# A mixture-of-experts decoder step: TensorE takes the experts by pairs

## The chip, the cores and the metric

The kernel runs on one core of a Trainium2 chip. The metric is the device time of one execution in microseconds (us). TensorE (PE) multiplies matrices, with its weight loads shown apart as PEld; VectorE is DVE, ScalarE is ACT, GpSimd is POOL, and SyncE (SP) issues transfers. DMA engines move data between HBM and the on-chip memory. Semaphores tie the engines together: an engine's instructions run in the order in which they are written, and a wait holds back all that is written behind it on that engine.

## The reference

One decoder layer over 520 tokens (512 of a prompt and 8 samples), model width 1024, all in float32. A convolution group and a recurrent group are mixed, and then comes the mixture of experts, where the change lies. Cut to that part:

```python
x = layer_norm(ALPHA * x + h)
scores = sigmoid(x @ router_w)                 # 64 experts, top 8 of 4 groups
# for each token t and each of its 8 experts e, with gate weight g:
hb = silu(x[t] @ exp_gate[e]) * (x[t] @ exp_up[e])     # 1024 -> 256
routed[t] += (hb @ exp_down[e]) * g                    # 256 -> 1024
shared = (silu(x @ sh_gate) * (x @ sh_up)) @ sh_down
x = layer_norm(ALPHA * x + shared + routed)
```

Each expert has three weight matrices of 1 MB (gate, up, down), 3 MB in all, and 64 experts make 192 MB. Every expert's weights are read once from HBM.

## The kernel before

The kernel does the projections, the recurrence and the router first. The last stage with the experts is one function, `experts` (line 2224), with a function for every engine. An expert is a `Job(q)`, q from 0 to 63, and each is run for a list of up to 96 tokens (`CAP`). Experts with more tokens are served afterwards by `each_job`, if there are any.

For one expert:

- **POOL** gathers the rows of the listed tokens from HBM with three indirect transfers (`gather`, line 965) into one of four places of `x_pieces`, and later adds the expert's result rows into HBM with one indirect transfer (`add_rows`, line 2442). Even experts add into `scr_f[0]`, odd ones into `scr_f[1]`; an add waits for the one before it of the same parity.
- **DVE** turns the gathered rows so that TensorE can use them (`turn_pieces`, line 2372), into one of two places of `x_list_t`. It multiplies the activated gate by up (`gate_mul`, lines 2403 and 2405), and scales the second half of the result (`weigh_dve`, line 2433). It also makes the lists: `build_in_group` (line 910), `read_group` (lines 930 to 934) once in four experts, `place_pieces` (line 943) and `place_weights` (lines 952, 954).
- **TensorE** does `gate_up` (line 2387, 64 matmuls in the source, 128 in the profile) and `down` (line 2415, 4 in the source, 8 in the profile), and once in four experts `make_group` (line 921), which picks the lists of four later experts.
- **ACT** does the sigmoid (`gate_act`, line 2396) and scales the first half of the result (`weigh_act`, line 2425).
- **SP** loads the weights. There are six slots (`SLOTS`), and the order of the issues is written out: gate q, up q, down q-1. Gate and up of expert q wait until `gate_up` of expert q-6 is over; down of expert q-1 waits until `down` of expert q-7 is over (lines 2447 to 2455).

The results of `gate_up` lie in one of two buffers of PSUM (`pgu`), those of `down` in a single one with two halves (`pyl`): a half of `down(q)` waits until the same half of expert q-1 has been scaled (`y_act` for the first half, `y_dve` for the second).

TensorE's order before is `gate_up(q+1)`, then `down(q)`, for q from 0 to 63, with `gate_up(0)` in front. At the very end the last `gate_up` is cut in two: the gate half of expert 63, `down(62)`, the up half of 63, `down(63)`. The closing part then needs the adds of experts 61 and 62: SP reads `scr_f[1]` back after the add of expert 61 (line 2470) and `scr_f[0]` after the add of expert 62 (line 2477). The result of expert 63 is not added in HBM but by a matmul (line 2541). DVE joins the two (line 2663), TensorE sums them (line 2548), and the last layer norm follows.

POOL's order before: wait until `gate_up(q+1)` is over, add the rows of expert q-1, gather for expert q+4. The last four adds have no such wait.

Of the kernel before, what the change touches and what calls it, by code (L numbers as in the profile page):

```python
# [43 lines left out]
E = 64  # L44
# [9 lines left out]
GROUP = 4  # L54
# [2169 lines left out]
def experts(nc, m, ctx_out, work):  # L2224
# [32 lines left out]
    AHEAD = NB  # L2257
    COUNT_AT = 9
# [116 lines left out]
    def gate_up(pe, job, parts=(0, 1)):  # L2375
# [4 lines left out]
        for part in parts:  # L2380
# [9 lines left out]
        if 1 in parts:  # L2390
            last.then_inc(gu_done, 1)
# [93 lines left out]
    def tensor(pe):  # L2485
        pe.wait_ge(m.f_taken, 2 * 2)
        gate_up(pe, Job(0))
        for q in range(E):
            if q + 1 < E:
                gate_up(pe, Job(q + 1), (0, 1) if q + 2 < E else (0,))  # L2490
            if q > 0 and q % GROUP == 0 and q + GROUP < E:
                make_group(nc, m, pe, q // GROUP + 1, pl)
            if q == 0:
                pe.wait_ge(m.sample_moved, 2)
                pe.wait_ge(m.f_taken, 2 * 3)
            down(pe, Job(q))
            if q == 0:
                make_group(nc, m, pe, 1, pl)
            if q + 2 == E:
                gate_up(pe, Job(q + 1), (1,))  # L2500
# [69 lines left out]
    def vector(dve):  # L2570
# [25 lines left out]
        gate_mul(dve, Job(0))  # L2596
        for q in range(E):
            if q % GROUP != 0 and q + AHEAD < E:
                place_pieces(nc, m, dve, Job(q + AHEAD))
                place_weights(nc, m, dve, ch, Job(q + AHEAD))  # L2600
            if q + 2 < E:
                turn_pieces(dve, Job(q + 2))
            if q == 0:
                for later in range(GROUP, 2 * GROUP):
                    build_in_group(nc, m, dve, later)
            if q + 2 < E:
                gate_mul(dve, Job(q + 1))
            if q > 0 and q % GROUP == 0 and q + AHEAD < E:
                read_group(nc, m, dve, ch, q // GROUP + 1, pl)
                place_pieces(nc, m, dve, Job(q + AHEAD))  # L2610
            if q == 0:
                for i in range(NT):
                    dve.wait_ge(m.f_stored[i], 16)
            if q == LAST - 2:
                dve.wait_ge(tokens_ready, 1)
                nc.vector.tensor_scalar(of_last, of_last, row_weight[0:CAP, Job(LAST).l, 0:1], None, ALU.is_equal).then_inc(of_last_ready, 1)
            weigh_dve(dve, Job(q))
            if q == 0:
                read_group(nc, m, dve, ch, 1, pl)
                place_pieces(nc, m, dve, Job(AHEAD))  # L2620
            if q % GROUP == 0 and q + AHEAD < E:
                place_weights(nc, m, dve, ch, Job(q + AHEAD))
            if q + 2 * GROUP < E:
                build_in_group(nc, m, dve, q + 2 * GROUP)
            if COUNT_AT <= q < COUNT_AT + 4:
                count_jobs(q - COUNT_AT)
# [370 lines left out]
```

## Time and profile before

| what | value |
|---|---|
| median of 3 runs | 1085.68 us (1081.99 to 1089.48) |
| the profiled execution, its own time | 1092.21 us |
| its span | 1090.5 us |
| TensorE matmuls busy | 1035.1 us, 95% |
| weight loads busy | 749.5 us, 69% |
| VectorE busy | 709.9 us, 65% |
| GpSimd busy | 329.1 us, 30% |
| ScalarE busy | 227.7 us, 21% |
| bytes moved by DMA | 282.74 MB |

The span is the time from the first to the last instruction in the profile; what lies around it is 1.7 us. The profiled execution is 6.5 us longer than the median, and longer than each of the three timed runs.

### The profile page before, as it was taken

What the parts mean: (1) busy time and instruction counts of PE and PEld (TensorE: products, weight loads), DVE (VectorE), ACT (ScalarE), POOL (GpSimd) and SP (SyncE); (2) the same over time, 40 slices, a digit from 0 to 9 for tenths busy, and PEclk for the clock granted to TensorE, in tenths of its full rate; (3) what the DMA queues carried; (4) which work ended last, traced back from release to release, by engine and by line L of the source; (5) the groups of instructions that cost most, each with busy time, mean ns of one, the idle gap of its engine ahead of it and who ended that gap; (6) DMA issues with size and microseconds to landing.
All of it is one profiled execution on the core that took longest, in us unless ns stands there. A gap on an engine that the chain in (4) does not pass through costs nothing.

```text
span 1090.5 us, 32814 instructions
## 1 busy us (share of the span) xinstructions
PE 1035.1 (95%) x14466; PEld 749.5 (69%) x14467; DVE 709.9 (65%) x1543; ACT 227.7 (21%) x472; POOL 329.1 (30%) x330
## 2 busy tenths in 40 slices
PE   7999999788889999999999999999999999999976
PEld 6877888576664357677776777777777777777742
DVE  0689868769867596985669665555555555555417
ACT  2144622022246512011110111111111111111114
POOL 2000010000000000245556555545545554545412
PEclk9998999888778999999999999999999999999998
DMA  7221223250056437689999999999999999999963
GB/s 225 62 72 42 58 52 91 38 164 7 6 170 219 147 124 282 266 313 370 390 385 388 381 383 390 386 394 379 390 386 392 392 389 389 390 388 377 361 199 135
DMA packets 92044, 282.74 MB, mean 259 GB/s; under 512 B 22552, under 2 KB 49689, under 8 KB 67061
## 3 DMA queue, kind: packets, MB, share of 16 engines
q1 hardware_dynamic: 74685, 243.55, 57.9%
q0 software_dynamic: 16272, 33.84, 12.1%
q10 hardware_dynamic: 944, 3.24, 0.8%
q8 instruction: 114, 1.87, 0.7%
q14 instruction: 29, 0.24, 0.1%
HBM read 260.93 MB, written 36.25 MB: 273 GB/s over the span
## 4 chain that ended last, share of the span: by engine, by line
PE 68%; DVE 7%; ACT 1%; issue 1%; DMA 1%; POOLq 0%; DVEq 0%; SPq 0%
PE ph L2387 31%; PE ph L2415 20%; PE ph L1553 3%; PE ph L1571 2%; PE pz_late L1594 1%; PE ph L1696 1%; DMA scr_f<-arena,row 1%; PE pst L1467 1%; PE pz_late L1511 1%; DVE w_exp L167 1%; PE pz_late L1512 1%; PE pt L1486 1%; PE pt L2548 1%; PE pt L921 0%; PE ph L1446 0%
## 5 line engine op out<-in xcount | busy, mean ns | idle before, releaser
L2387 PEld LDWEIGHTS ph<-arena,w_exp 128*64 128x64 f32 x8192 | 340.3, 138 | 51.0 <-issue 47.5
L2387 PE MATMUL ph<-arena,w_exp 128*64 128x96 f32 x8192 | 352.3, 247 | 1.7 <-DVE arena L2372 1.7
L2415 PE MATMUL ph<-w_exp,arena 128*96 128x512 f32 x512 | 235.1, 602 | 1.2 <-DVE arena L2405 1.2
L965 POOL DMA_INDIRECT x_area<-scr_x,piece_row x192 | 203.5, 1060 | 82.3 <-issue 54.4
L511 PE MATMUL pz<-w_exp 128*128 128x260 f32 x672 | 160.2, 397 | 0.3 <-ACT w_exp L326 0.3
L2442 POOL DMA_INDIRECT scr_f<-arena,row x63 | 93.9, 1490 | 212.9 <-PE ph L2387 171.8
L2415 PEld LDWEIGHTS ph<-w_exp,arena 128*96 128x96 f32 x512 | 78.2, 162 | 110.3 <-issue 102.2
L511 PEld LDWEIGHTS pz<-w_exp 128*128 128x128 f32 x672 | 130.8, 197 | 23.9 <-issue 2.9
L2433 DVE TENSOR_SCALAR arena<-ph,row_weight 96x512 f32<-96x512 f32 x64 | 47.8, 747 | 137.3 <-PE ph L2415 134.7
L2372 DVE STREAM_TRANSPOSE arena<-x_area 128x768 f32<-128x768 f32 x64 | 104.2, 1628 | 5.1 <-DMA x_area<-scr_x,piece_row 4.8
L2396 ACT ACTIVATE arena<-ph 128x192 f32<-128x192 f32 x64 | 21.1, 330 | 408.0 <-PE ph L2387 401.3
L167 DVE SCALAR_TENSOR_TENSOR w_exp<-arena,w_exp 128x512 f32<-128x512 f32 x120 | 90.0, 750 | 3.8
L2403 DVE TENSOR_TENSOR arena<-arena,ph 128x192 f32<-128x192 f32 x64 | 22.5, 351 | 88.9 <-ACT arena L2396 88.9
L2425 ACT ACTIVATE arena<-ph,row_weight 96x512 f32<-96x512 f32 x64 | 43.7, 682 | 111.1 <-PE ph L2415 99.3
L1571 PE MATMUL ph<-w_exp 128*128 128x512 f32 x128 | 56.9, 596 | 0.0
L943 DVE TENSOR_SCALAR piece_row<-found 32x3 uint32<-32x3 f32 x240 | 40.9, 170 | 4.4
L1571 PEld LDWEIGHTS ph<-w_exp 128*128 128x128 f32 x128 | 23.7, 190 | 28.8 <-issue 28.4
L797 POOL COPY w_exp<-w_exp 128x8 f32<-128x8 f32 x4 | 2.6, 654 | 129.1 <-DVE w_exp L715 129.1
L952 DVE COPY row_weight<-found 32x2 f32<-32x2 f32 x180 | 37.0, 206 | 3.1
L910 DVE TENSOR_TENSOR arena<-slot_index,position 128x480 bf16<-128x480 f32 x60 | 38.4, 644 | 0.0
L1356 POOL MEMSET arena<- 128x128 f32 x1 | 0.2, 205 | 113.5 <-PE ph L1411 113.5
L1364 POOL MEMSET arena<- 128x64 f32 x1 | 0.2, 151 | 110.7 <-PE ph L1583 110.7
(400 smaller groups left out, 1069.3 us busy)
## 6 DMA issues: line engine op xcount, KB each, us to landing
w_exp<-in_exp_up_dram SPq DMA_DIRECT2D x64, 1024.0 KB, 25.8
w_exp<-in_exp_down_dram SPq DMA_DIRECT2D x64, 1024.0 KB, 27.1
w_exp<-in_exp_gate_dram SPq DMA_DIRECT2D x64, 1024.0 KB, 22.8
w_exp<-in_w_in_dram SPq DMA_DIRECT2D x22, 512.0 KB, 3.9
w_exp<-in_x_prompt_dram SPq DMA_DIRECT2D x8, 512.0 KB, 5.4
w_exp<-in_w_out_dram SPq DMA_DIRECT2D x2, 2048.0 KB, 11.7
w_exp<-scr_f SPq DMA_DIRECT2D x8, 512.0 KB, 5.3
x_area<-scr_x,piece_row POOLq DMA_INDIRECT x192, 7.2
```

Of the source, the lines that this page charges most:

```text
L167: self.ch.link(self.nc.vector.scalar_tensor_tensor(out, u, w, out, ALU.mult, ALU.add))
L511: last = nc.tensor.matmul(banks(pz[0:w, c % 2, :])[:, b, :], m.w_col[:, c % WB, k, 0:w], halves(m.x_t[:, k, :])[:, b, :], start=(k == 0), ...
L910: nc.vector.tensor_tensor(m.members[:, e], m.slot_index[:].unsqueeze(1).broadcast_to([P, NT, CAP]), src.unsqueeze(2).broadcast_to([P, NT, ...
L943: last = nc.vector.tensor_scalar(m.piece_row[32 * quad:32 * (quad + 1), s, :], m.found[rows, :, 0], float(QUADS), float(QUADS * TT + quad) ...
L965: nc.gpsimd.indirect_dma_start(m.x_pieces[:, s, r, :], None, m.scr_x1.rearrange("t (q c) -> (t q) c", q=QUADS), bass.IndirectOffsetOnAxis( ...
L1571: last = nc.tensor.matmul(ph[0:n, i % 2, c * 512:(c + 1) * 512], lhs, w_out[c][:, kw, :], start=(part == 0 and k == 0), stop=(part == 1 an ...
L2372: nc.vector.transpose(x_list_t[:, s % 2].rearrange("p k (r t) -> p r k t", r=RUNS), m.x_pieces[:, s].rearrange("p r (c k) -> p r k c", k=K ...
L2387: last = nc.tensor.matmul(pgu[64 * half:64 * half + 64, s % 2, (2 * part + j) * CAP:(2 * part + j + 1) * CAP], w[job.slot][:, k, f0:P * ha ...
L2415: last = nc.tensor.matmul(pyl[0:CAP, c, :], hid[:, s % 2, j, :], m.expert_down[job.slot][:, j, c * 512:(c + 1) * 512], start=(j == 0), sto ...
L2425: nc.scalar.activation(y_list[:, s % 2, 0:512], pyl[0:CAP, 0, :], ACT.Copy, scale=row_weight[0:CAP, job.l, 1:2]).then_inc(y_act, 1)
L2433: nc.vector.tensor_scalar(y_list[:, s % 2, 512:1024], pyl[0:CAP, 1, :], row_weight[0:CAP, job.l, 1:2], None, ALU.mult).then_inc(y_dve, 1)
L2442: nc.gpsimd.indirect_dma_start(m.scr_f[s % 2], bass.IndirectOffsetOnAxis(ap=row[:, job.l:job.l + 1], axis=0), y_list[:, s % 2, :], None, b ...
```

## The change

TensorE's order in the loop of the experts becomes, for a pair of experts a and b = a+1: `gate_up(a)`, `gate_up(b)`, the group's list if it is due, `down(a)`, `down(b)`. The cut of the last `gate_up` in two falls away. The other engines follow:

- DVE places what was due for expert b+4 only behind `weigh_dve(a)`, and turns the pieces of expert b+2 ahead of `weigh_dve(a)`.
- ACT does both sigmoids, then both scalings.
- POOL waits once a pair, until `gate_up(b)` is over, and then adds the rows of expert a-1, gathers for a+4, adds the rows of a, gathers for b+4. The last round (a = 62), with the adds of experts 61 and 62, has this wait too.
- The four parts of `count_jobs` move from experts 9 to 12 to the pairs 10, 12, 14 and 16.

SP's text is not changed, and neither is any buffer. The core of the diff, without the two lines of constants:

```diff
@@ -2372,12 +2372,12 @@
         nc.vector.transpose(x_list_t[:, s % 2].rearrange("p k (r t) -> p r k t", r=RUNS),
                             m.x_pieces[:, s].rearrange("p r (c k) -> p r k c", k=KD)).then_inc(x_ready, 1)
 
-    def gate_up(pe, job, parts=(0, 1)):
+    def gate_up(pe, job):
         q, s = job.q, job.s
         pe.wait_ge(x_ready, q + 1)
         if job.has_before(2):
             pe.wait_ge(hid_ready, q - 1)
-        for part in parts:
+        for part in range(2):
             w = (m.expert_gate, m.expert_up)[part]
             pe.wait_ge((m.gate_loaded, m.up_loaded)[part][job.slot], job.filled)
             for j in range(2):
@@ -2387,8 +2387,7 @@
                         last = nc.tensor.matmul(pgu[64 * half:64 * half + 64, s % 2, (2 * part + j) * CAP:(2 * part + j + 1) * CAP],
                                                 w[job.slot][:, k, f0:P * half + P:2], x_list_t[:, s % 2, k, :],
                                                 start=(k == 0), stop=(k == KD - 1))
-        if 1 in parts:
-            last.then_inc(gu_done, 1)
+        last.then_inc(gu_done, 1)
 
     def gate_act(act, job):
         q, s = job.q, job.s
@@ -2484,20 +2483,18 @@
 
     def tensor(pe):
         pe.wait_ge(m.f_taken, 2 * 2)
-        gate_up(pe, Job(0))
-        for q in range(E):
-            if q + 1 < E:
-                gate_up(pe, Job(q + 1), (0, 1) if q + 2 < E else (0,))
-            if q > 0 and q % GROUP == 0 and q + GROUP < E:
-                make_group(nc, m, pe, q // GROUP + 1, pl)
-            if q == 0:
+        for a in range(0, E, 2):
+            for q in (a, a + 1):
+                gate_up(pe, Job(q))
+            if a > 0 and a % GROUP == 0 and a + GROUP < E:
+                make_group(nc, m, pe, a // GROUP + 1, pl)
+            if a == 0:
                 pe.wait_ge(m.sample_moved, 2)
                 pe.wait_ge(m.f_taken, 2 * 3)
-            down(pe, Job(q))
-            if q == 0:
+            down(pe, Job(a))
+            if a == 0:
                 make_group(nc, m, pe, 1, pl)
-            if q + 2 == E:
-                gate_up(pe, Job(q + 1), (1,))
+            down(pe, Job(a + 1))
 
         def body(k, ex):
             pe.wait_ge(y_act, E)
@@ -2593,39 +2590,47 @@
                 ch.link(nc.vector.tensor_scalar(m.job_base[:], m.job_base[:], 1.0, float(CAP), ALU.add, ALU.mult))
                 nc.vector.tensor_copy(m.job_table[:, 0:1], m.cnt[0:1, 2, E - 1:E]).then_inc(jobs_counted, 1)
 
-        gate_mul(dve, Job(0))
-        for q in range(E):
-            if q % GROUP != 0 and q + AHEAD < E:
-                place_pieces(nc, m, dve, Job(q + AHEAD))
-                place_weights(nc, m, dve, ch, Job(q + AHEAD))
-            if q + 2 < E:
-                turn_pieces(dve, Job(q + 2))
-            if q == 0:
+        def place(q):
+            place_pieces(nc, m, dve, Job(q))
+            place_weights(nc, m, dve, ch, Job(q))
+
+        for a in range(0, E, 2):
+            b = a + 1
+            if a % GROUP != 0 and a + AHEAD < E:
+                place(a + AHEAD)
+            gate_mul(dve, Job(a))
+            if a + 2 < E:
+                turn_pieces(dve, Job(a + 2))
+            if a == 0:
                 for later in range(GROUP, 2 * GROUP):
                     build_in_group(nc, m, dve, later)
-            if q + 2 < E:
-                gate_mul(dve, Job(q + 1))
-            if q > 0 and q % GROUP == 0 and q + AHEAD < E:
-                read_group(nc, m, dve, ch, q // GROUP + 1, pl)
-                place_pieces(nc, m, dve, Job(q + AHEAD))
-            if q == 0:
+            gate_mul(dve, Job(b))
+            if a > 0 and a % GROUP == 0 and a + AHEAD < E:
+                read_group(nc, m, dve, ch, a // GROUP + 1, pl)
+                place_pieces(nc, m, dve, Job(a + AHEAD))
+            if b + 2 < E:
+                turn_pieces(dve, Job(b + 2))
+            if a == 0:
                 for i in range(NT):
                     dve.wait_ge(m.f_stored[i], 16)
-            if q == LAST - 2:
+            weigh_dve(dve, Job(a))
+            if a == 0:
+                read_group(nc, m, dve, ch, 1, pl)
+                place_pieces(nc, m, dve, Job(AHEAD))
+            if a % GROUP == 0 and a + AHEAD < E:
+                place_weights(nc, m, dve, ch, Job(a + AHEAD))
+            if b + AHEAD < E:
+                place(b + AHEAD)
+            if a + 2 * GROUP < E:
+                build_in_group(nc, m, dve, a + 2 * GROUP)
+            if a == LAST - 3:
                 dve.wait_ge(tokens_ready, 1)
                 nc.vector.tensor_scalar(of_last, of_last, row_weight[0:CAP, Job(LAST).l, 0:1], None, ALU.is_equal).then_inc(of_last_ready, 1)
-            weigh_dve(dve, Job(q))
-            if q == 0:
-                read_group(nc, m, dve, ch, 1, pl)
-                place_pieces(nc, m, dve, Job(AHEAD))
-            if q % GROUP == 0 and q + AHEAD < E:
-                place_weights(nc, m, dve, ch, Job(q + AHEAD))
-            if q + 2 * GROUP < E:
-                build_in_group(nc, m, dve, q + 2 * GROUP)
-            if COUNT_AT <= q < COUNT_AT + 4:
-                count_jobs(q - COUNT_AT)
-            if q + 2 == E:
-                gate_mul(dve, Job(q + 1))
+            weigh_dve(dve, Job(b))
+            if b + 2 * GROUP < E:
+                build_in_group(nc, m, dve, b + 2 * GROUP)
+            if COUNT_AT <= a < COUNT_AT + 8:
+                count_jobs((a - COUNT_AT) // 2)
 
         def body(k, ex):
             dve.wait_ge(o_added, 16 * k)
@@ -2687,12 +2692,12 @@
             work.store_f(i)
         for i in range(NT):
             act.wait_ge(m.f_stored[i], 16)
-        for q in range(E):
-            if q + 2 < E:
-                gate_act(act, Job(q + 1))
-            weigh_act(act, Job(q))
-            if q + 2 == E:
-                gate_act(act, Job(q + 1))
+        for a in range(0, E, 2):
+            if a > 0:
+                gate_act(act, Job(a))
+            gate_act(act, Job(a + 1))
+            for q in (a, a + 1):
+                weigh_act(act, Job(q))
 
         def body(k, ex):
             act.wait_ge(o_x_turned, k + 1)
@@ -2735,13 +2740,15 @@
         pool.wait_ge(m.f_done, NT)
         nc.gpsimd.iota(view(m.arena, AT_X - TT, TT)[:], pattern=[[1, TT]], base=-TT, channel_multiplier=0,
                        allow_small_or_imprecise_dtypes=True).then_inc(tokens_ready, 1)
-        for q in range(E - AHEAD):
-            pool.wait_ge(gu_done, q + 2)
-            if q > 0:
-                add_rows(pool, Job(q - 1))
-            gather(nc, m, pool, Job(q + AHEAD))
-        for q in range(E - AHEAD - 1, LAST):
-            add_rows(pool, Job(q))
+        for a in range(0, LAST, 2):
+            pool.wait_ge(gu_done, a + 2)
+            if a > 0:
+                add_rows(pool, Job(a - 1))
+            if a + AHEAD < E:
+                gather(nc, m, pool, Job(a + AHEAD))
+            add_rows(pool, Job(a))
+            if a + 1 + AHEAD < E:
+                gather(nc, m, pool, Job(a + 1 + AHEAD))
 
         def body(k, ex):
             pool.wait_ge(o_rows_ready, 4 * k + 4)
```

TensorE at the start of the experts' loop, before. Line 2387 is `gate_up`, line 2415 is `down`, line 921 is `make_group`; an expert's `gate_up` is 64 of the rows' matmuls:

```order
L2387 MATMUL ph<-arena,w_exp 64x96 x128
L2415 MATMUL ph<-w_exp,arena 96x512 x4
L921 MATMUL pt<-arena,table 32x96 x20
L2387 MATMUL ph<-arena,w_exp 64x96 x64
L2415 MATMUL ph<-w_exp,arena 96x512 x4
L2387 MATMUL ph<-arena,w_exp 64x96 x64
L2415 MATMUL ph<-w_exp,arena 96x512 x4
```

And now (`down` is line 2414 there):

```order
L2387 MATMUL ph<-arena,w_exp 64x96 x128
L2414 MATMUL ph<-w_exp,arena 96x512 x4
L921 MATMUL pt<-arena,table 32x96 x20
L2414 MATMUL ph<-w_exp,arena 96x512 x4
L2387 MATMUL ph<-arena,w_exp 64x96 x128
L2414 MATMUL ph<-w_exp,arena 96x512 x8
L2387 MATMUL ph<-arena,w_exp 64x96 x128
```

The first two experts' gate and up stood together before too. `down(1)` has moved ahead of `gate_up(2)`, and so on for each odd expert.

TensorE at the end of the loop, before:

```order
L2415 MATMUL ph<-w_exp,arena 96x512 x4
L2387 MATMUL ph<-arena,w_exp 64x96 x32
L2415 MATMUL ph<-w_exp,arena 96x512 x4
L2387 MATMUL ph<-arena,w_exp 64x96 x32
L2415 MATMUL ph<-w_exp,arena 96x512 x4
```

And now:

```order
L2387 MATMUL ph<-arena,w_exp 64x96 x128
L2414 MATMUL ph<-w_exp,arena 96x512 x8
L2387 MATMUL ph<-arena,w_exp 64x96 x128
L2414 MATMUL ph<-w_exp,arena 96x512 x8
```

`down(61)` now stands ahead of both `gate_up(62)` and `gate_up(63)`, and `down(62)` behind the whole of `gate_up(63)`.

DVE in the loop, from a turn of pieces on, before (2372 is `turn_pieces`, 2403 and 2405 `gate_mul`, 2433 `weigh_dve`, 910 `build_in_group`, 943 to 954 the placing):

```order
L2372 STREAM_TRANSPOSE arena<-x_area 128x3x8x32
L2403 TENSOR_TENSOR arena<-arena,ph 128x192
L2405 TENSOR_TENSOR arena<-arena,ph 128x192
L2433 TENSOR_SCALAR arena<-ph,row_weight 96x512
L910 TENSOR_TENSOR arena<-slot_index,position 128x480
L943 TENSOR_SCALAR piece_row<-found 32x3 x4
```

And now:

```order
L2372 STREAM_TRANSPOSE arena<-x_area 128x3x8x32
L2402 TENSOR_TENSOR arena<-arena,ph 128x192
L2404 TENSOR_TENSOR arena<-arena,ph 128x192
L2372 STREAM_TRANSPOSE arena<-x_area 128x3x8x32
L2432 TENSOR_SCALAR arena<-ph,row_weight 96x512
L943 TENSOR_SCALAR piece_row<-found 32x3 x4
```

A second turn of pieces now stands between the product of expert b and the scaling of expert a.

## Rows read from the trace of the kernel before

**Rows 1.** The page: TensorE's granted clock and DMA's busy share, 40 slices

```profile
PEclk9998999888778999999999999999999999999998
DMA  7221223250056437689999999999999999999963
```

**Rows 2.** Busy time by stretch, the loop of the experts in one row

```profile
core 0: us, PE busy (x) PEld busy (x) DVE busy (x) ACT busy (x) POOL busy (x), PEclk, DMA share, GB/s
476.00:1040.00 564.00, 562.29 (x8715) 407.79 (x8711) 332.81 (x871) 61.98 (x123) 284.53 (x245) 1.00 1.02 384
```

**Rows 3.** The chain that ended last, loop's start: start us, us, what

```profile
470.01 10.71 PE ph L2387 x256
480.73 3.60 PE ph L2415 x8
...
484.66 5.43 PE ph L2387 x128
```

**Rows 4.** Timeline inside one down: weight loads, start us, us

```profile
702.14 0.16 PEld L2415 LDWEIGHTS ph<-w_exp,arena 128*96 128x96 f32 x1 [0.27 <-issue]
...
702.57 0.16 PEld L2415 LDWEIGHTS ph<-w_exp,arena 128*96 128x96 f32 x1 [0.27 <-issue]
```

**Rows 5.** Gate loads issued in 470:520, 700:800, 900:1000; last number: us to landing

```profile
w_exp<-in_exp_gate_dram SPq DMA_DIRECT2D x6, 1024.0 KB, 8.2
...
w_exp<-in_exp_gate_dram SPq DMA_DIRECT2D x11, 1024.0 KB, 25.9
...
w_exp<-in_exp_gate_dram SPq DMA_DIRECT2D x10, 1024.0 KB, 35.2
```

**Rows 6.** Single down loads of experts 53, 61 and 62: duration ns, start, landing

```profile
L990 SPq DMA_DIRECT2D w_exp<-in_exp_down_dram x1: 2458/2458/2458, 918.5 to 918.5; - x1
...
DMA to landing us min/median/max: 34.7/34.7/34.7
...
L990 SPq DMA_DIRECT2D w_exp<-in_exp_down_dram x1: 2593/2593/2593, 999.4 to 999.4; - x1
...
DMA to landing us min/median/max: 34.3/34.3/34.3
...
L990 SPq DMA_DIRECT2D w_exp<-in_exp_down_dram x1: 2331/2331/2331, 1010.2 to 1010.2; - x1
...
DMA to landing us min/median/max: 33.4/33.4/33.4
```

**Rows 7.** The chain that ended last, from gate_up of expert 62 to the reading back

```profile
1033.29 5.43 PE ph L2387 x128
...
1045.12 3.62 PE ph L2415 x8
...
1048.77 0.76 DVE arena L2433
...
1050.36 9.67 DMA scr_f<-arena,row
...
1060.10 3.82 DMA w_exp<-scr_f
```

**Rows 8.** Down of expert 6, issued at 484.4, and gate of 5, at 453.6: landing

```profile
L990 SPq DMA_DIRECT2D w_exp<-in_exp_down_dram x1: 328/328/328, 484.4 to 484.4; - x1
...
DMA to landing us min/median/max: 9.5/9.5/9.5
...
DMA to landing us min/median/max: 4.9/4.9/4.9
```

**Rows 9.** GpSimd's gathers, a turn of pieces on DVE, an add of rows

```profile
L965 POOL DMA_INDIRECT x_area<-scr_x,piece_row x180: 994/1038/3286, 487.7 to 1026.0; - x180
...
DMA to landing us min/median/max: 4.8/7.2/8.3
...
708.86 1.65 DVE L2372 STREAM_TRANSPOSE arena<-x_area 128x768 f32<-128x768 f32 x1
...
711.68 1.48 POOL L2442 DMA_INDIRECT scr_f<-arena,row  x1 [3.08 <-PE ph L2387]
```

More of the change, by code:

```diff
@@ L2257, in experts @@
     AHEAD = NB
-    COUNT_AT = 9
+    COUNT_AT = 10
     KA = 512 // CAP if 512 // CAP < KD else KD // 2
```

## The prediction

> **What bounds the kernel now.** I began with the page's slices [rows 1]: TensorE is at nine tenths or more and its clock is at full from the middle of the span on, which is where the experts are. The DMA row is what the reader should stop at: it is at nine in the same slices. The stretch from 476 to 1040 us [rows 2] says it in one line: matmuls busy for 562.29 of 564.00 us at a granted clock of 1.00 (2.4 GHz), and the DMA engines busy at a share of 1.02 with 384 GB/s. Both look full. Which of the two sets the end must be read from waits, and TensorE has none for weights before: gate_up follows down without a gap, 5.43 and 3.60 us apart in the chain [rows 3], so 9.03 us an expert. TensorE sets the pace.
>
> But DMA is not ahead, it is falling behind. A gate load lands 8.2 us after its issue at the start of the loop, 25.9 us in the middle and 35.2 us towards the end [rows 5]. The queue grows although the demand is even, so the engines deliver more slowly than TensorE consumes. The down loads give the pace: expert 53's lands at 918.5 + 34.7 = 953.2, expert 61's at 999.4 + 34.3 = 1033.7 [rows 6]. That is 80.5 us for 8 experts, 10.06 us each against TensorE's 9.03. The six slots are a store of prefetched weights that is used up along the loop. At the end little is left: down of 62 lands at 1010.2 + 33.4 = 1043.6 and is used at 1045.12 [rows 6, 7], 1.5 us later.
>
> The end of the chain [rows 7]: down(62) is over at 1048.74, DVE scales, the add into HBM is issued at 1050.36, lands 9.67 us later, and only then is the sum read back. So what counts is when down(62) ends.
>
> **The change, part by part.**
>
> *TensorE's joins.* Two gate_ups in a row take 10.71 us from start to the next work, against 2 x 5.43 = 10.86: 0.15 saved a join [rows 3]. For two downs there is no row; weight loads inside one follow each other at 702.57 - 702.14 = 0.43 us [rows 4], so eight take 3.44 against 3.60 with the passage to gate_up: 0.16 saved. A pair needs 10.71 + 3.44 + 3.60 = 17.75 us instead of 18.06, which is 8.88 an expert.
>
> *Where TensorE would be, if nothing held it.* gate_up(62) starts at 1033.29 before [rows 7]. Ahead of it lie, of the new joins, 30 of the first kind (the first pair was joined already) and 31 of the second, 4.5 + 5.0 = 9.5 us, and down(61) is added, 3.60. So it would start at 1027.4, down(61) at 1023.8, and down(62), now behind the whole of gate_up(63), would end at 1027.4 + 10.71 + 3.44 = 1041.6, which is 7.1 us earlier than before.
>
> *What is late next: the down matrices.* SP's text is unchanged, so the order in the queue is the same, and a queue that never runs dry delivers at the same times. But down(b) is now wanted right behind down(a), ahead of the next gate_up. down(61) would start at 1023.8 and its weights land at 1033.7: 9.9 us late. Going back in pairs, down(53) would start at 1023.8 - 4 x 17.75 = 952.8 with weights at 953.2; this is the first pair that waits, and each later one waits for about 2 x 10.06 - 17.75 = 2.4 us. From 1033.7 the new order needs down(61) 3.60, two gate_ups 10.71 and down(62) 3.44, so down(62) ends at 1051.4: 2.7 us LATER than before. The old order did gate_up(62) while down(61) was still under way; the new one stands in line behind it. Down of 62 at 1043.6 is in time for 1048.0.
>
> *The queue at the start.* gate(8) may be asked for only when gate_up(2) is over, and down(1) is now ahead of that: 3.60 - 0.16 = 3.44 us later, about 493.5 instead of 490.1. The queue ahead of it is empty at 484.4 + 9.5 = 493.9 [rows 8]. A lone gate load takes 4.9 us to land (expert 5's [rows 8]), one that follows another 10.06 / 3 = 3.35 us. So 493.5 + 4.9 = 498.4 against 493.9 + 3.35 = 497.2: a hole of 1.2 us, bounds 0 (gathers fill it) and 3.44 (the whole delay). I take 1.2, since the two events almost touch. A full queue never gives back what it lost, so it is on the path. Later even experts have a longer queue ahead of them, and I cost these at nothing.
>
> *The other engines.* With T the end of gate_up(b), POOL issues an add (1.48), three gathers (1.04 each), an add and three gathers with 0.3 between [rows 9]; the last gather goes out near T + 10.5 and lands 7.2 us later, at most 8.3, so at T + 17.7 to 18.8 [rows 9]. DVE takes it up a pair later, near T + 19.0, and ahead of weigh_dve(a). The second half of down(b) needs that scaling by T + 17.75 + 5.2; less 0.76 for it, 1.65 for the turn [rows 7, 9] and 0.2 for semaphores, the turn may start until T + 20.3. So 1.5 us are free, and beyond that the wait for weights covers it: nothing. ACT and the single result buffer are likewise covered. The adds of b's rows now leave one gate_up pair later, which delays a scaling of DVE, not TensorE.
>
> *The tail.* The add of expert 61 now waits for gate_up(63); its readback comes later, but the add of 62 is still last, and it leaves 1.6 us behind the end of down(62) as before. The 9.67 us of its landing held a readback beside it before and will hold it after: nothing, bounds -2 to +3.
>
> **Sum.** +2.7 + 1.2 = +3.9 us. On the profiled execution that is 1092.21 + 3.9 = 1096.1 us; it is 6.5 us above the median of the timed runs, so for the median I say 1085.68 + 3.9 = 1089.6 us. A measurement of this kernel tells about 1% (10.9 us) from no change.
>
> **A rule beside it.** The rows show 384 GB/s at a share of 1.02 [rows 2]. The Trainium skill, page "DMA: Bandwidth & Descriptors", section "Measured", gives 425 GB/s for a large load on one core alone. By that an expert would take an estimated 10.06 x 384 / 425 = 9.1 us, the slots would hold, and the first rival below would be the result. The trace disagrees: the engines are full at 384.
>
> **The rivals.**
>
> *The gain arrives.* If DMA is somewhat faster in the timed runs than in the profiled one, down(61) is there in time. Deciding point: it must land 3.9 us earlier to break even, and 9.9 (with the hole, 11.1) for the full 7.1 us, which is 1.8% to 2% of the 560 us in which the queue is full. Then 1085.68 - 7.1 = 1078.6 us. For it speaks that the timed runs are shorter than the profiled one; against, that nothing says where the 6.5 us went. Chance 0.30, with what lies between (1077 to 1087).
>
> *The queue runs dry in bursts* (slower). The gates of experts 8, 10, 12 and 14 are each asked for 3.44 us later. If the queue is empty each time, four holes of up to 3.44 us make 13.8, and with the 2.7 the time is 1085.68 + 16.5 = 1102 us. It decides itself at a backlog of about 3.4 us when such a gate is issued. Against it: the backlog already grows by 27.0 us over the loop with TensorE at 9.03 us an expert [rows 5], and would grow faster at 8.88. Chance 0.13.
>
> *The gathers come late.* If a gather lands over 9.8 us after its issue, the turn holds weigh_dve(a) and so down(b). 2 us over 31 pairs are 62, of which the weights' wait covers 9.9; even half of that is 1110 us. 8.3 was the longest before. Chance 0.04.
>
> *It does nothing:* the order on TensorE is really changed, so this would need joins that cost nothing and weights in time: 1085.7 us. Chance 0.03.
>
> My forecast (1087 to 1094) has 0.50. The range leaves out the two slow rivals and little else: 1078 to 1097 us. Faster by over 1% (under 1074.8) needs more than the full gain: 0.05. Slower by over 1% (over 1096.5): 0.15, from the two slow rivals. The rest is 0.80.
>
> **What the profile after would show.** gate_ups as pairs of 10.7 us and downs as pairs of 7.0; TensorE waiting for down loads in the last five or so pairs, ahead of the second down, and nowhere for long before expert 50; down(62) over near 1052.6; DMA at full share throughout; a small dip near 493 us. If TensorE never waits for weights and down(62) ends near 1042, the first rival is true. If DVE's turns wait for gathers, it is the third. I am wrong above all if landing times are no property of the queue alone: if the bursts of the new order, or the profiler, change what DMA delivers by 1%, the sign turns.

## The result and the profile after

The changed kernel is slower by three quarters of a per cent: median 1094.7 us (1087.24 to 1105.8, 26 runs) against 1086.82 us of the kernel before (1081.79 to 1092.9, 26 runs), a ratio of 1.0075 with the interval 1.0056 to 1.0093, or 8.2 us. The forecast was 1089.6 us, range 1078 to 1097.

The profiled execution of the changed kernel spans 1090.0 us and that of the kernel before 1090.5, which seems to say that nothing was lost. The first `gate_up` explains it: it starts at 463.43 here and at 469.94 there, 6.5 us earlier by chance (over the profiled runs of this study it lies between 459 and 470). The loop itself, from the first weight load of `gate_up(0)` to the last of `down(62)`, takes 585.2 us against 577.8. What lies behind it takes 41.4 us against 42.8. So the two traces are compared by the loop and not by the span.

The stretch [rows 2] of the changed kernel (same columns):

```profile
476.00:1040.00 564.00, 553.08 (x8589) 404.07 (x8589) 326.07 (x862) 62.25 (x123) 285.09 (x242) 1.00 1.01 381
```

TensorE's matmuls now leave 10.9 us free, where 1.7 were free before. DMA is as full as it was, and the clock is at 1.00 (2.4 GHz) in both. The chain at the loop's start, middle and end answers to [rows 3, 7]; start us, us, what:

```profile
499.74 1.41 issue
501.92 1.96 PE ph L2414 x4
503.87 10.71 PE ph L2387 x256
514.91 7.04 PE ph L2414 x16
...
575.86 3.53 PE ph L2387 x81
579.72 5.50 PE ph L2387 x127
585.22 0.81 issue
586.03 2.22 PE ph L2387 x48
...
1026.66 3.60 PE ph L2414 x8
1030.26 1.38 issue
1031.64 3.65 PE ph L2414 x8
1035.29 10.71 PE ph L2387 x256
1046.00 3.62 PE ph L2414 x8
1051.24 5.89 DMA scr_f<-arena,row
1057.21 5.82 DMA w_exp<-scr_f
```

Where nothing waits, a pair is 10.71 + 7.04 = 17.75 us, to the hundredth what the prediction worked out. But the pairs do not follow each other without gaps. TensorE's waits in this kernel between 470 and 1060 us; engine, line <- what it waited for, us in total, times, longest:

```profile
PE ph L2414 <- DVE arena L2432: 4.9, 3, 2.4
PE ph L2387 <- issue: 4.3, 8, 1.0
PE ph L2414 <- issue: 1.4, 1, 1.4
```

Over [rows 2]'s stretch, 476 to 1040 us, the kernel before has one row, a single wait of 1.7 us at 577 us for a turn behind `count_jobs`:

```profile
PE ph L2387 <- DVE arena L2372: 1.7, 1, 1.7
```

I measured what this view rounds away by the starts of consecutive weight loads: each excess over the undisturbed spacing is a wait. The loop's 7.4 us are then made up like this (the joins with the figure of the prediction):

| part | us |
|---|---|
| joins that are gone | -9.5 |
| the one wait of before, gone | -1.8 |
| waits inside `gate_up` (12 places; none before) | +7.7 |
| downs of experts 1 and 3 | +4.4 |
| other downs, down(61) with 1.4 among them | +4.2 |
| down(62) behind the whole of gate_up(63) | +2.6 |
| sum | +7.6 |

By the same starts two experts took 2 x 9.04 = 18.08 us before and an undisturbed pair takes 17.75, so the joins gave 0.33 us a pair, 10.1 in all, and the sum is then +7.0. Either way the table meets the 7.4 within half a microsecond.

Three things in this table are not in the prediction: the waits inside `gate_up`, those of the first pairs, and the price of the end as a row of its own.

**The first pairs.** Timeline of the changed kernel at the down of expert 3:

```profile
499.68 1.56 DVE L2372 STREAM_TRANSPOSE arena<-x_area 128x768 f32<-128x768 f32 x1 [4.35 <-DMA x_area<-scr_x,piece_row]
501.15 0.71 DVE L2432 TENSOR_SCALAR arena<-ph,row_weight 96x512 f32<-96x512 f32 x1
501.92 1.96 PE L2414 MATMUL ph<-w_exp,arena 128*96 128x512 f32 x4 [2.42 <-DVE arena L2432]
```

DVE waits 4.35 us for a gather, turns, scales expert 2's rows, and only then may TensorE write the second half of down(3): it waits 2.42 us. This is the third rival at one place. Over the loop DVE waits for gathers 27 times, for 30.1 us, where it was 7 times and 4.3 us. A gather lands in 8.2 us, at most 9.9 (before 7.2 and 8.3 [rows 9]).

**The hole in the DMA queue.** Busy time by stretch (columns as in [rows 2]), changed kernel:

```profile
486.00:490.00 4.00, 4.00 (x104) 4.00 (x100) 3.13 (x13) 0.33 (x1) 3.08 (x4) 1.00 0.48 69
```

In these 4 us the engines moved 69 GB/s. The last weights asked for were those of down(6), at 477.85; what was to follow is gate(8), and its issue stands in the changed kernel's timeline so:

```profile
488.94 0.33 SPq L978 DMA_DIRECT2D w_exp<-in_exp_gate_dram  x1
```

That is 25.5 us after the loop's start. In the kernel before:

```profile
490.13 0.33 SPq L978 DMA_DIRECT2D w_exp<-in_exp_gate_dram  x1
```

There it was 20.2 us. The matrix takes 6.3 us to land now and took 6.8 then, so it arrives 4.8 us later.

**Inside `gate_up`.** The two waits at 579.7 and 586.0 us in the chain above stand in the middle of a `gate_up`, behind 81 and 208 of the pair's 256 matmuls. No matrix is due there (gate and up change at 64, 128 and 192; all twelve waits lie at 81 to 90 or 200 to 247), and the view names nobody: "issue". What the DMA queues show around them is a queue of its own, "q8 instruction", which moves the engines' code. The changed kernel's queues in 577.0 to 578.5 (queue, kind: packets, MB, share of 16 engines):

```profile
q8 instruction: 1, 0.02, 4.0%
```

And in 583.4 to 583.9:

```profile
q8 instruction: 1, 0.02, 11.8%
```

By the trace the two packets start at 577.4 and 583.7, and TensorE goes on at 579.72 and 586.03: 2.3 us behind each. It is so with all twelve (2.2 to 2.4 us). Over the whole run this queue moved, by the page of either kernel:

```profile
q8 instruction: 114, 1.87, 0.7%
```

That is 16 KB a packet, and in the loop there is one for every 256 matmuls and weight loads of TensorE (mean distance 255.9; it wanders, with a median of 268). An unbroken pair of `gate_up`s is 512 of these in 10.71 us, or 256 in 5.36 us. While the queue is full, the packets of the changed kernel are never less than 5.8 us apart (one, behind 1036 us, where the loads end, is at 5.2); the tenth of them with the least distance lies at 6.0 and half at over 6.5. Where the code is used up faster than it comes, TensorE stands. Before, a `down` with its 16 slow instructions in 3.60 us stood between any two `gate_up`s, and half of the distances were over 8.5 us.

The places of the waits say the same more sharply. Count TensorE's matmuls and weight loads from the loop's start: the twelve waits, and two more of under 0.1 us, come at numbers that leave 246 or 247 when divided by 256. The same remainder holds in all seven other pair kernels below that have such waits, 83 waits in all, and most of them come at the same experts again and again (11, 13, 21, 39, 49, 57). The two waits inside a `gate_up` that do not fit are both in all_three and have other causes, told there. A wait that keeps to every 256th instruction, whatever the order of the other engines, belongs to the code and not to the data.

### The profile page after: what moved, and what is told of

It reads as the page before. It is cut to its first block, busy times and chain, and to the rows that moved or that the text cites. A ratio compares the mean times of both kernels' runs of the same rounds, so it can differ in the third digit from the quotient of the medians.

```text
span 1090.0 us, 32813 instructions
## 1 busy us (share of the span) xinstructions
PE 1018.7 (93%) x14466; PEld 741.8 (68%) x14467; DVE 710.3 (65%) x1543; ACT 227.8 (21%) x472; POOL 332.3 (30%) x330
## 4 chain that ended last, share of the span: by engine, by line
PE 57%; DVE 8%; DMA 6%; issue 5%; ACT 2%; POOL 1%; POOLq 0%; DVEq 0%; SPq 0%; ACTq 0%
PE ph L2387 28%; PE ph L2414 17%; DMA x_area<-scr_x,piece_row 3%; PE ph L1571 2%; DMA scr_f<-arena,row 2%; PE pz_late L1594 1%; PE pst L1467 1%; POOL x_area L965 1%; PE ph L1553 1%; DMA w_exp<-scr_f 1%; PE ph L1446 1%; PE pt L2545 1%; PE pz_late L1511 0%; PE ph L1451 0%; PE pz_late L1512 0%
## 5 line engine op out<-in xcount | busy, mean ns | idle before, releaser
L2387 PE MATMUL ph<-arena,w_exp 128*64 128x96 f32 x8192 | 348.5, 247 | 4.4 <-issue 4.3
L2414 PE MATMUL ph<-w_exp,arena 128*96 128x512 f32 x512 | 229.8, 599 | 6.5 <-DVE arena L2432 4.9
L965 POOL DMA_INDIRECT x_area<-scr_x,piece_row x192 | 201.3, 1048 | 86.0 <-issue 50.4
L2441 POOL DMA_INDIRECT scr_f<-arena,row x63 | 98.9, 1569 | 214.1 <-PE ph L2387 187.9
L943 DVE TENSOR_SCALAR piece_row<-found 32x3 uint32<-32x3 f32 x240 | 45.2, 188 | 4.4
L952 DVE COPY row_weight<-found 32x2 f32<-32x2 f32 x180 | 34.2, 190 | 3.1
```

The source lines that it names most:

```text
L943: last = nc.vector.tensor_scalar(m.piece_row[32 * quad:32 * (quad + 1), s, :], m.found[rows, :, 0], float(QUADS), float(QUADS * TT + quad) ...
L965: nc.gpsimd.indirect_dma_start(m.x_pieces[:, s, r, :], None, m.scr_x1.rearrange("t (q c) -> (t q) c", q=QUADS), bass.IndirectOffsetOnAxis( ...
L2387: last = nc.tensor.matmul(pgu[64 * half:64 * half + 64, s % 2, (2 * part + j) * CAP:(2 * part + j + 1) * CAP], w[job.slot][:, k, f0:P * ha ...
L2414: last = nc.tensor.matmul(pyl[0:CAP, c, :], hid[:, s % 2, j, :], m.expert_down[job.slot][:, j, c * 512:(c + 1) * 512], start=(j == 0), sto ...
L2441: nc.gpsimd.indirect_dma_start(m.scr_f[s % 2], bass.IndirectOffsetOnAxis(ap=row[:, job.l:job.l + 1], axis=0), y_list[:, s % 2, :], None, b ...
```

## The experiments

Each kernel was timed beside the kernel before. The theories that the expectations weigh are the one on record (down matrices late), and as rivals those that the trace after suggested.

**1 and 2. A light queue.** In both kernels the down loads in the loop bring a quarter of the matrix, so that no matrix can be late.

```diff
+    n = 2 * D if q < SLOTS else D // 2
-    sp.dma_start(m.expert_down[s].rearrange(...), one_expert(m.exp_down, q))
+    sp.dma_start(m.expert_down[s].rearrange(...)[:, 0:n], one_expert(m.exp_down, q)[:, 0:n])
```

> The kernel before, but in the loop a down load brings a quarter of its matrix (256 KB instead of 1 MB), so its output is not the reference's. An expert then asks for 2.25 MB of weights instead of 3, and the DMA queue should be ahead of TensorE. TensorE waited for no weights before, so every theory expects no change beyond its one stall and what the tail gains: 1083 to 1087 us, ratio to before 0.995 to 1.000.

> The changed kernel with the same quarter loads. Queue theory (TensorE and the gathers are late because the DMA queue is full): every wait goes, also those for gathers, and the joins' gain arrives: 7 us below the kernel before with quarter loads, 1077 to 1080 us. Order theory (a turn of pieces stands ahead of weigh_dve(a), and TensorE's 512 instructions in a row outrun the fetch of its instructions): the waits inside the gate_ups (7.7 us in the profile of the change) and at the first two pairs (4.4 us) stay, only the 1.6 us for the weights of expert 61 go: 1089 to 1094 us. Telling rows: pauses in the middle of a gate_up, and DVE's waits for gathers, 30 us in the change.

Before so lightened: 1083.84 us against 1086.22, ratio 0.9995 (0.997 to 1.0019), loop 577.8 us, as with whole loads. So weights cost the kernel before nothing, as the prediction said. The change so lightened: 1085.43 us, ratio 0.9989 (0.9966 to 1.0012), loop 574.9 us. The change's loss of 0.75% is gone, and its loop is 2.9 us shorter than that of before; the whole gain of 9.5 us does not show (2.6 us of the changed end are in this loop too, see 5 and 6). Neither expectation was met: the waits inside the `gate_up`s went, as the queue theory had it, and those at the first pairs stayed, as the order theory had it. Its row (columns as in [rows 2]):

```profile
480.00:1030.00 550.00, 544.71 (x8476) 399.55 (x8474) 323.13 (x861) 62.46 (x123) 281.62 (x242) 1.00 0.93 310
```

TensorE stands still for 5.3 of the 550 us, by the waits (468 to 1050 us):

```profile
PE ph L2415 <- DVE arena L2433: 3.8, 3, 2.1
PE ph L2415 <- DVE arena L2405: 1.5, 2, 1.2
```

No wait inside a `gate_up` is left at all, while the code is the same. What is left are downs that wait for DVE. A gather lands in 4.3 us in the median, for 8.3 in the change over the same 550 us. And two packets of code can come in one stretch of 4.2 us (529.4 to 533.6), 3.6 us apart:

```profile
q8 instruction: 2, 0.03, 3.9%
```

So the distance of 5.8 us is no property of TensorE's; it belongs to the full queue.

**3. The turn behind the scaling.** On DVE the turn for expert b+2 goes behind `weigh_dve(a)`, as the order of before had it.

```diff
-            if b + 2 < E:
-                turn_pieces(dve, Job(b + 2))
             if a == 0:
                 for i in range(NT):
                     dve.wait_ge(m.f_stored[i], 16)
             weigh_dve(dve, Job(a))
+            if b + 2 < E:
+                turn_pieces(dve, Job(b + 2))
```

> The changed kernel, but on DVE the turn of pieces for expert b+2 stands behind weigh_dve(a) instead of ahead of it, so that a late gather no longer holds back down(b). Order theory: the waits in the downs (4.4 us in the first two pairs and 2.6 us later) go: 6 to 7 us less than the change, ratio to before 1.001 to 1.003. Queue theory: the weights of expert 61 then hold TensorE instead, since the DMA queue delivers at its own pace, and at most 2 us come back: ratio 1.005 to 1.008.

Measured 1092.01 us, ratio 1.0054 (1.0029 to 1.0079), loop 583.0 us: 2.2 us less than the change. The intervals of the two overlap, so the times give a hint and no more. TensorE's waits, 480 to 1030 us:

```profile
PE ph L2414 <- issue: 3.4, 3, 2.8
PE ph L2387 <- issue: 2.9, 7, 0.8
PE ph L2414 <- ACT arena L2424: 1.9, 1, 1.9
```

The row for DVE's scaling is gone. In its place stand a wait for ScalarE and downs that wait for "issue": that of expert 55 at 974.3 us for 0.5 us, and that of expert 57 at 995.9 us for 2.8 us. The latter's weights land at 995.83. With one wait removed the predicted one comes to light.

**4. The down loads in the order in which they are wanted.** SP asks for both gates and ups of a pair, then for both downs.

```diff
-        for q in range(SLOTS, E):
-            sp.wait_ge(gu_done, q - SLOTS + 1)
-            load_gate(sp, m, q)
-            load_up(sp, m, q)
-            if q > SLOTS:
-                sp.wait_ge(y_done, 2 * (q - SLOTS))
-                load_down(sp, m, q - 1)
-        sp.wait_ge(y_done, 2 * (E - SLOTS))
-        load_down(sp, m, E - 1)
+        for a in range(SLOTS, E, 2):
+            for q in (a, a + 1):
+                sp.wait_ge(gu_done, q - SLOTS + 1)
+                load_gate(sp, m, q)
+                load_up(sp, m, q)
+            for q in (a, a + 1):
+                sp.wait_ge(y_done, 2 * (q - SLOTS + 1))
+                load_down(sp, m, q)
```

> The changed kernel with SP's order made to suit: gate and up of both experts of a pair, then both downs, so down(b) stands ahead of the next pair's gate and not behind it. Queue theory as predicted (the wait for down(61) is the price): down(61) lands about 6.6 us sooner, and 3 to 5 us come back. Order theory (that wait was only 1.6 us in the profile of the change): at most 1.6 us come back, ratio to before 1.006 to 1.009.

Measured 1095.08 us, ratio 1.0076 (1.005 to 1.0101): no gain by the times. The one "issue" in front of a down shrinks from 1.4 to 0.2 us, and the rest shrinks little (480 to 1030 us):

```profile
PE ph L2414 <- DVE arena L2432: 3.5, 3, 1.6
PE ph L2387 <- issue: 3.2, 7, 0.5
PE ph L2414 <- issue: 0.2, 1, 0.2
```

In this kernel TensorE was held back elsewhere for longer than the weights were late. The trace does not quite go with the times: its loop takes 580.7 us, 4.4 less than the change's, and it is that of the shortest of the eleven runs (1089.48 us). One execution does not tell how much of that is the edit's, and the times show nothing of it.

**5 and 6. The end.** tail_cut gives the change the end of before: `gate_up(63)` in two halves round down(62), and no wait ahead of the last adds (its diff; the steps of DVE and ScalarE for expert 63, which move along, are left out). before_tail gives the kernel before the end of the change.

```diff
+            gate_up(pe, Job(a))
+            gate_up(pe, Job(a + 1), (0, 1) if a + 2 < E else (0,))
...
+            if a + 2 == E:
+                gate_up(pe, Job(a + 1), (1,))
             down(pe, Job(a + 1))
...
-            pool.wait_ge(gu_done, a + 2)
+            if a + 2 < E:
+                pool.wait_ge(gu_done, a + 2)
```

> The changed kernel with the end of the kernel before: the last gate_up cut in two with down(62) between, and no wait for it ahead of the adds of experts 61 and 62. If the reordered end costs what the working says (down(62) stands behind the whole gate_up instead of half, 2.6 us, and a later readback), 2 to 3 us come back: ratio to before 1.004 to 1.006. If the weights of expert 62 hold it anyway, nothing: 1.0075.

> The kernel before with only the end of the change: the last gate_up in one piece ahead of down(62), and the adds of experts 61 and 62 behind it. The end alone then costs 2.6 us and up to 3 more for the readback that now meets the add: ratio 1.002 to 1.005. If the loop alone makes the change slow, the ratio is 1.000 to 1.001.

tail_cut: 1088.76 us against 1085.76, ratio 1.0032 (1.0009 to 1.0055). before_tail: 1089.32 us, ratio 1.0024 (1.0007 to 1.0041), which is 2.6 us; its loop is 2.6 us longer too (580.4). The price of the end is therefore 2.6 to 4.7 us by these two ratios, and it needs no pairs. The chain of before_tail, whose `gate_up(63)` is whole:

```profile
1039.59 5.43 PE ph L2387 x128
...
1050.25 7.04 DMA scr_f<-arena,row
```

Down(62) waits for 128 matmuls (5.43 us) where it waited for half as many. The last add and the readback behind it take 7.04 + 5.88 = 12.92 us here and 5.89 + 5.82 = 11.71 in the change, for 9.67 + 3.82 = 13.49 before [rows 7]: the tail behind down(62) did not get longer.

**7. All three.** The change with the edits of 3, 4 and 5.

> The changed kernel with all three repairs: the turn of pieces behind weigh_dve(a), the downs ahead of the next pair's gate in SP's order, the end cut as before. If the waits in the downs, the late down matrices and the end were all there is, it beats the kernel before by the joins less the 5 to 8 us of waits inside the gate_ups: ratio 0.998 to 1.002. If the DMA queue sets the end by itself, it stays at or above 1.000, since its last matrix lands 3 us before the kernel before needs it.

Measured 1083.33 us against 1085.76, ratio 0.9971 (0.9949 to 0.9993). It is the only full kernel of the study that is faster than before, and by little. The gain is not in the loop, which takes 580.5 us, 2.7 more than before; it lies behind down(62), where this trace takes 36.8 us for 42.8. The loop's row:

```profile
480.00:1030.00 550.00, 542.76 (x8472) 399.34 (x8469) 323.78 (x860) 61.12 (x121) 279.74 (x241) 1.00 1.02 386
```

Matmuls are busy for 542.76 us where the change has 540.46 in the same stretch and the kernel before 548.29. The waits, 480 to 1030 us:

```profile
PE ph L2387 <- issue: 3.0, 4, 0.8
PE ph L2415 <- ACT arena L2425: 2.6, 1, 2.6
PE ph L2415 <- issue: 0.9, 2, 0.6
PE ph L2387 <- DMA w_exp<-in_exp_up_dram: 0.7, 1, 0.7
```

The hole is gone as well, though gate(8) still stands behind down(1) on TensorE; the stretch in which it was awaited:

```profile
488.00:492.00 4.00, 4.00 (x102) 4.00 (x100) 3.74 (x16) 0.00 (x0) 2.48 (x3) 1.00 1.02 424
```

Two costs remain. The waits inside `gate_up` are 6.4 us by the spacing of the loads: some 5.1 at 11 places of the code, 0.9 for a late up matrix (expert 61, the last row above) and 0.3 between the two `gate_up`s of the last pair. And the end shows the predicted mechanism moved by one matrix: its chain has 3.5 us of waiting in front of down(62).

```profile
1043.83 3.51 issue
1047.34 3.66 PE ph L2415 x8
```

Why it is shorter behind down(62) can be read from the last two adds. Down(61) stands ahead of `gate_up(62)` here and its add no longer waits for `gate_up(63)`, so the add of expert 61 is issued 13.6 us ahead of the last add (1039.02 and 1052.62), for 6.4 us before, and the readback of its rows starts 5.6 us ahead of the last add's issue, for 0.5. The last add then lands in 6.03 us, for 9.67, which is 3.6 of the 6.0 us. No run changed this order alone.

**8. All three with a light queue.**

> The three repairs together with the quarter loads for down, so its output is not the reference's. No wait inside the gate_ups and none for weights should be left, and the joins' 9.5 us should show almost whole, less 2 to 4 us of waits in the first pairs: ratio to before 0.991 to 0.995. If pairs cost something that no wait shows, it stays near the 0.999 of the changed kernel with quarter loads.

Measured 1071.36 us (four runs), ratio 0.9865 (0.9848 to 0.9882), loop 571.5 us. DMA is busy at a share of 0.93, and inside the `gate_up`s TensorE waits 0.6 us in all:

```profile
480.00:1030.00 550.00, 547.19 (x8583) 404.11 (x8583) 322.00 (x859) 61.76 (x122) 277.52 (x242) 1.00 0.93 307
```

The waits, 480 to 1030 us, of which only the last is inside:

```profile
PE ph L2416 <- ACT arena L2426: 2.1, 1, 2.1
PE ph L2416 <- DVE arena L2406: 0.6, 1, 0.6
PE ph L2388 <- issue: 0.2, 1, 0.2
```

The same light queue gave the kernel before 0.05%. So with a light queue and the other engines in order, pairs are worth 1.3% (14 us). That is not the joins alone. In the loop these two traces differ by 6.3 us (571.5 for 577.8): the joins' 10.1 and the wait of before, less waits that are left, most of them at the downs of the first two pairs. Behind down(62) they differ by another 7.1 us (35.2 for 42.3). There the last add lands in 4.60 us (its chain):

```profile
1037.65 4.60 DMA scr_f<-arena,row
```

The light queue by itself does not do that: in light_before the last add takes 9.27 us. What differs is again the readback of expert 61's rows, which starts 7.0 us ahead of the last add here and 1.7 us ahead in light_before.

**9. Is SP's order worth anything?** turn_tail is all_three without edit 4.

> The changed kernel with two of the three repairs: turn of pieces behind weigh_dve(a) and the end cut, SP's order left as it is. All three together gave 0.9971. If SP's order is worth nothing, as it was by itself, this is 0.997 to 0.998 too; if the late down matrices bite once the other waits are gone, as the prediction said of them, it is 1.000 to 1.002, and TensorE waits for down(b) in the last pairs.

Measured 1090.8 us against 1087.55, ratio 1.0022 (0.9988 to 1.0056), for 0.9971 with the edit. The point values differ by 0.5%, about 5.5 us, though the intervals touch, so that the times alone do not show the edit's worth. The trace shows downs that wait for their weights in four of the last six pairs, as the prediction had it: the weights of experts 53, 55, 57 and 61 land at 953.32, 972.02, 993.62 and 1031.09 us, and TensorE takes up each of these downs within 0.1 us. Its timeline at down(57):

```profile
993.71 5.34 PE L2415 MATMUL ph<-w_exp,arena 128*96 128x512 f32 x8 [3.31 <-issue]
```

And of the waits:

```profile
PE ph L2415 <- issue: 5.0, 3, 3.3
```

Before the second down of the pair TensorE stands 3.31 us; the whole of such waits is 5.0 us. All_three has 4.4 us of them up to 1050 us, 3.5 of these at down(62), and the two loops are equal (580.9 and 580.5 us). So by the traces SP's order moved the wait to the last matrix more than it took it away, and the two executions differ behind down(62), 40.2 for 36.8 us.

**10. How full is too full?** All three with three quarters of each down matrix.

> All three repairs, and a down load brings three quarters of its matrix, so its output is not the reference's. An expert then asks for 2.75 MB of weights, 9 per cent less than the whole, just under what the queue delivers. If waits inside the gate_ups need DMA engines that are fully busy, most go and the ratio is 0.987 to 0.990, as with quarter loads (0.9865). If they grow evenly with the bytes, two thirds of them stay, 4 us: 0.990 to 0.993.

Measured 1079.92 us, ratio 0.9937 (0.9907 to 0.9967), loop 574.2 us. No wait for weights is left, but the waits inside `gate_up` are still 5.5 us, at a share of 0.99:

```profile
480.00:1030.00 550.00, 544.81 (x8471) 399.95 (x8470) 325.77 (x860) 61.69 (x122) 279.52 (x242) 1.00 0.99 364
```

The view of waits puts them at 2.9 us, the starts of the weight loads at 5.5:

```profile
PE ph L2388 <- issue: 2.9, 6, 1.1
```

That separates the two: a queue that is 6% lighter (364 GB/s for 386) rids TensorE of late matrices, and not of late code. At a share of 0.93 late code was all but gone; what lies between was not run. Neither expectation was met, since all of these waits stayed and not two thirds.

## Why the prediction came out as it did

The time lay in the range and near the likeliest case (1087 to 1094), whose sign was right; its +3.9 us is half of the measured 7.9 by the medians, 8.2 by the ratio. A good part of that is luck. The wait that was named as the price took 1.4 us, and the loss came from waits that the sum had at nothing or not at all. By steps:

- **TensorE's joins, -9.5 us: right.** 10.71 and 7.04 us stand in the chain; by the weight loads it was 10.1.
- **Nothing gained at the end, since down matrices are late (+2.7): the mechanism is real, its size in this kernel was wrong.** Down(61) was to start at 1023.8 and be 9.9 us late. It was wanted at 1030.26 and waited 1.38. Counted from the loop's start TensorE came to it 566.8 - 553.9 = 12.9 us later than the prediction had it, while the weights came 568.2 - 563.8 = 4.4 us later, so most of the lateness was already spent elsewhere. turn_tail, with those other waits removed, has the downs waiting from expert 53 on, where the prediction put the first one; down_first alone gained nothing by the times, and what the same edit gains in all_three is not shown (0.5% by point values whose intervals touch).
- **The hole at gate(8), +1.2 us: too small.** It measured 4.8 us. The bound of 3.44 counted down(1) alone; down(1) itself waited 2.1 us for a scaling, and the gate behind it. The rival of bursts had the mechanism right for the first of its four holes. The delay shows again in the 4.4 us by which the weights of down(61) came later. The cost lies under the late matrices, so it isn't added to the sum.
- **The other engines, at nothing: failed.** The gathers land in 8.2 us, the longest in 9.9, where the rows had 7.2 and 8.3, which uses up the 1.5 us of margin, and DVE's wait reached TensorE in the first pairs (4.4 us) and at single downs later (some 2.8 us). It isn't the 2 us a pair of the third rival: in most pairs the turn comes just in time.
- **The rate of the queue: right over the loop.** 381 to 386 GB/s at a share of 1.01 to 1.02 in every kernel with whole loads, so the first rival's faster queue did not come. The 425 GB/s of the Trainium skill (page "DMA: Bandwidth & Descriptors", section "Measured") are reached in single stretches, 424 GB/s in the row of all_three at 488 us, and not over the loop.
- **The tail, at nothing: right behind down(62), wrong ahead of it.** The prediction had down(62) behind the whole of gate_up(63) inside its -7.1 and let the late matrix cover it. before_tail shows it to cost 2.6 us by itself. Behind down(62) the change takes 1.4 us less than before (41.4 and 42.8), inside the bounds of -2 to +3.
- **What no step had: TensorE waits for its own code, 7.7 us.** It is the largest term. Nothing in the trace of before showed such a wait, but two numbers there could have asked for it: the packets of the instruction queue 256 instructions apart, and a `gate_up` pair that is through 256 in 5.36 us. That these waits are for code is inferred from four things: every one in the change's trace ends 2.2 to 2.4 us behind the start of a packet of this queue, none lies at a border of matrices, they keep to every 256th instruction through eight kernels, and they all but vanish with a light queue while the code stays. An experiment with less code in a `gate_up` wasn't made, and how the queue comes to hold a packet back was not looked into.

The terms put right, by the loop: -9.5 - 1.8 + 7.7 + 4.4 + 4.2 + 2.6 = +7.6 us, where the loops of the profiled executions differ by 7.4. From the loop's start to the end they differ by 6.0, and the medians by 7.9; what lies ahead of the loop moves by several us from one execution to the next, so one trace a side can't be asked for more.

## What to carry to other kernels

A wait that is forecast behind a new order must be set against all others that the order brings: waits that overlap are not paid twice, and an edit that cures one may only bring out the next (turn_late took away the waits for DVE and uncovered those for weights; all_three moved the wait for weights to the last matrix). When weights fill the DMA queue, look at what else shares it: small gathers, adds, and the program's own code, which a run of short instructions without a break uses up fastest. And compare traces by the stretch that the change touches; here the spans differed by 0.5 us the wrong way. The stretch behind it wants its own look: all_three's gain lies there and not in the loop that was changed.

## What the runs showed of the hardware

Code for TensorE comes in packets of 16 KB through the same DMA engines as the data, one for every 256 of its matmuls and weight loads. With the engines at a share of 0.99 to 1.02 nine in ten of the packets came 5.98 us or more apart; with 0.93, in light_after and light_all, nine in ten came 4.5 us or more apart and the closest 3.5. Matmuls of 96 columns with a weight load each use a packet in 5.36 us, and behind a full queue TensorE then stood at some of the packets, for up to 1.3 us. In the full queue a gather of rows landed in 7.2 to 9.0 us in the median of 480 to 1030 us, with the light one in 4.3 and 4.4 in the two pair kernels. Adds of rows hardly changed: 9.2 us in the median before and 9.0 in light_before. The landing of the kernel's last add went with the readback of the other half's rows. Where that had started 7.2, 7.0, 5.6, 3.0, 2.4, 1.7 and 0.5 us ahead of the add's issue, the add took 4.39, 4.60, 6.03, 6.51, 7.85, 9.27 and 9.67 us (three_quarters, light_all, all_three, tail_cut, turn_tail, light_before, before). Where it started 0.3 to 0.4 us behind, the add took 5.9 to 8.6 us.
